# A decoder block on eight cores: 52 weight pieces rounded DRAM to DRAM in the first part, four per block pair

## The chip, the cores and the metric

One Trainium2 chip, all eight of its cores. The time is the device time of the slowest core, in microseconds (us). Each core has TensorE (PE), VectorE (DVE), ScalarE (ACT), GpSimd (POOL) and SyncE (SP), which work asynchronously and meet at semaphores, and sixteen DMA engines, on which all DMA queues run. SP and GpSimd issue DMAs in this kernel. Queue 1 (hardware) carries SP's, queue 0 (software) GpSimd's. Only GpSimd's DMAs change the type of the data on the way.

## The reference

One decoder layer over x (4 × 4096 × 1024, f32) with 256 memory tokens per batch. All is causal.

```python
h = rms_norm(x, g_mix)
rq, rk, rv, rg, sq, sk, sv = split(h @ w_in)          # 7 groups of 512 columns
ro = chunkwise_retention(rotary(rq), rotary(rk), rv)  # 4 heads, state carried over 128-token chunks
ro = rms_norm(ro) * silu(rg)
so = stick_breaking_attention(norm(sq), norm(sk), sv) # 8 heads, w = beta * prod(1 - beta)
x = x + concat(ro, so) @ w_out
x = x + softmax(norm(rms_norm(x) @ w_xq) @ xk.T) @ xv @ w_xo   # 4 heads, xk, xv from mem
x = x + square(relu(rms_norm(x) @ w_up)) @ w_down
```

## The kernel before

A core takes one batch and every other 128-token block of it as its own (odd block numbers of 32, after a shift by a block on one core of the two). It computes keys, values and the retention state for all 32 blocks, and everything else for its 16 own blocks.

**First part.** The seven groups of input weights (WIN, in the region BIGA) are loaded and rounded by GpSimd's DMAs and stay in SBUF. Then the list of `mixer_order` is run through by all engines in the same order. Two blocks (an even one, then an odd, own one) make a pair. For each block TensorE projects rk, rv, sk, sv, for an own one also rq, rg, sq. The scores (`sc`), the output (`u`) and the norm of an own block c are computed in the next pair. At `sc` TensorE waits for rkT and rqT, the transposed rotated keys and queries. VectorE rotates, SP transposes by DMA: rkT at line 1188, rqT at 1193, keys to KT at 1196, queries to sqT at 1200, the result to roT at 1204. GpSimd's queue has two things per pair: the load of the tokens two pairs ahead (line 1121, issued once TensorE is done with `sq` of the last own block), and the copy of the state Tf to bf16 (line 1156).

**The late weights.** The weights of the later projections are 52 pieces of 128 × 2048 (f32 in DRAM as `wsrc`): xk and xv 8, out 4, xq 4, xo (piece kind x2) 4, up 16, down 16. TensorE reads them from a ring of four buffers (WRING) in the part of BIGA that the input weights leave. Token tile 0 of four uses all 52, tiles 1 to 3 all but xk and xv again: 184 uses, the list CHUNKS. In its first use a piece is rounded by a DMA of GpSimd straight into the ring (`round_chunk`, line 1133). While TensorE uses it, SP writes it back to DRAM as bf16 (`wbf`, line 1247, planned by `keep_plan`). Later uses load it from `wbf` on SP (line 1255). The first four pieces are rounded when TensorE is done with the last `sq` (lines 1157 to 1159); each next one in the sweep unit behind the one that frees its buffer, waiting for TensorE and for the write back of the piece before it.

**Sweeps.** The stick-breaking attention is 288 units (`sweep_units`): tile, head pair, query block, group of up to four key blocks. TensorE makes scores, ScalarE the sigmoids, VectorE a running product and GpSimd and VectorE products with it; SP transposes the weights (line 1242), and TensorE multiplies with the values four units later. `fill_plan` puts one piece of work of the late projections in each unit, tile t of the projections beside the sweeps of tile t + 1 and on. `load_plan` says at which unit a ring buffer is filled again. Every engine walks the same plan. After unit 288 TensorE has the rest of the projections alone.

Of the kernel before, what the change touches and what calls it, by code (L numbers as in the profile page):

```python
# [24 lines left out]
LOG_GAMMA = [float(np.log1p(np.float32(-(2.0 ** (-5.0 - h))))) for h in range(4)]  # L25
GAMMA256 = [math.exp(lg * 256.0) for lg in LOG_GAMMA]
N_CHUNKS = 52
RING = 4

GROUPS = {'rk': 0, 'rv': 1, 'sk': 2, 'sv': 3, 'rq': 4, 'rg': 5, 'sq': 6}  # L30
# [7 lines left out]
def own(b):  # L38
    return b % 2 == 1
# [76 lines left out]
N_UNITS = len(UNITS)  # L116
# [42 lines left out]
PLAN = fill_plan()  # L159

CHUNKS = [(h, ('xk', 0, h)) for h in range(4)] + [(4 + c, ('xv', 0, c)) for c in range(4)]
# [10 lines left out]
def chunk_for(kind, t, n):  # L172

    if kind in ('xk', 'xv', 'dn'):
        return CHUNK_OF[kind, t, n]
    return CHUNK_OF[kind, t, n | 1]


def load_plan():

    done = {}
    for s, pieces in enumerate(PLAN):
        for p in pieces:
            done[p[:3]] = s
    loads = [[] for _ in PLAN]
    for q in range(RING, len(CHUNKS)):
        loads[min(done[CHUNKS[q - RING][1]] + 1, len(PLAN) - 1)].append(q)
    return loads


LOADS = load_plan()


def keep_plan():

    begun = {}
    for s, pieces in enumerate(PLAN):
        for p in pieces:
            if p[0] in ('op', 'xq', 'x2', 'up', 'dn') and p[1] == 0:
                begun.setdefault(chunk_for(*p[:3]), s)  # L200
    keeps = [[] for _ in PLAN]
    for q, s in begun.items():
        keeps[s].append(q)
    return keeps


KEEPS = keep_plan()
assert all(s < N_UNITS for s, qs in enumerate(LOADS) for q in qs if q < N_CHUNKS)


def build_program(at):

    nc = bass.Bass("TRN2", target_bir_lowering=False)
# [2 lines left out]
    def din(name, shape, dt):  # L216
        return nc.dram_tensor(name, list(shape), dt, kind="ExternalInput").ap()
# [4 lines left out]
    wind = din("win", [7, 128, 4096], F32)  # L222
    wsrcd = din("wsrc", [N_CHUNKS, 128, 2048], F32)
    gcolsd = din("gcols", [128, 60], F32)
# [4 lines left out]
    invfd = din("invf", [128, 64], F32)  # L229
    wbf = nc.dram_tensor("wbf", [N_CHUNKS, 128, 2048], BF16).ap()  # L230
    outd = nc.dram_tensor("out", [D, 2048], F32, kind="ExternalOutput").ap()
# [9 lines left out]
    def sem(name):  # L241
        return es.enter_context(nc.semaphore(name))
# [39 lines left out]
    A = cut.bf(4096).rearrange("p (k t) -> p k t", k=8)  # L282
    WRING = [cut.bf(2048) for _ in range(RING)]
    XQT, PT = U[:, 0:8, :], U[:, 8:16, :]
# [56 lines left out]
    pe_done, act_done, dve_done, pool_done = sem("pe_done"), sem("act_done"), sem("dve_done"), sem("pool_done")  # L341
# [1 line left out]
    win_in = [sem("win%d_in" % i) for i in range(7)]  # L343
    xt_in = [sem("xt%d_in" % i) for i in range(3)]
    rkT_in, rqT_in, skT_in, sqT_in, roT_in = (sem(n + "_in") for n in ("rkT", "rqT", "skT", "sqT", "roT"))
    kept_out = [sem("kept%d_out" % i) for i in range(N_CHUNKS)]
    ring_in = [sem("ring%d_in" % i) for i in range(RING)]
    first_in = [sem("first%d_in" % i) for i in range(RING)]

    def chunk_in(q):  # L350

        return (first_in[q % RING], 16 * (q // RING + 1)) if q < N_CHUNKS else (ring_in[q % RING], 16 * ((q - N_CHUNKS) // RING + 1))

    wk_in = [sem("wk%d_in" % i) for i in range(3)]
    x_in = [sem("x%d_in" % i) for i in range(8)]
    p_in = [sem("p%d_in" % i) for i in range(4)]
# [14 lines left out]
    for pieces in PLAN:  # L371
        for p in pieces:
            kind, t, n = p[:3]
# [30 lines left out]
    def tensor_program(pe):  # L404
# [95 lines left out]

        def weights(kind, t, n):
            q = chunk_for(kind, t, n)
            pe.wait_ge(*chunk_in(q))
            return WRING[q % RING]

        def square_sums(t, n, name, cols):
# [17 lines left out]
        def fill(p):  # L524
# [6 lines left out]
            elif kind == 'xk':  # L531
                pe.wait_ge(dve_done, at['MT'])
                w = weights(kind, t, n).rearrange("p (k n) -> p k n", k=8)
                released(p)
                for c in range(2):
# [3 lines left out]
            elif kind == 'xkn':  # L539
# [4 lines left out]
                t_.up(ins, 'xkss', n)  # L544
            elif kind == 'xv':
                w = weights(kind, t, n).rearrange("p (k n) -> p k n", k=8)
                released(p)
                for mb in range(2):
# [567 lines left out]
    def gpsimd_program(pool):  # L1116
        t_ = Tally(pool_done, at)

        def load_tokens(m):

            pool.dma_start(out=XTB[m % 3], in_=xt_v[:, :, m * 256:(m + 1) * 256]).then_inc(xt_in[m % 3], 16)

        def load_group(g):
            pool.dma_start(out=WIN[g], in_=wind[g].rearrange("p (k n) -> p k n", k=8)).then_inc(win_in[g], 16)

        def round_chunk(q):

            if q >= RING:
                kind, t, n = CHUNKS[q - RING][1]
                pool.wait_ge(pe_done, at['dn', t, n, 1] if kind == 'dn' else at[kind, t, n])  # L1130
                if kind not in ('xk', 'xv'):
                    pool.wait_ge(kept_out[CHUNKS[q - RING][0]], 16)
            pool.dma_start(out=WRING[q % RING], in_=wsrcd[CHUNKS[q][0]]).then_inc(first_in[q % RING], 16)

        t_.up(pool.memset(st[:], 0.0))
        t_.up(pool.memset(ones[:], 1.0))
        t_.up(pool.memset(Tf, 0.0), 'init')
        load_tokens(0)
        load_group(2)
        load_group(3)  # L1140
        load_tokens(1)
        load_group(0)
        load_tokens(2)
        load_group(1)
        for g in range(4, 7):
            load_group(g)
        for kind, b in order:
            if kind == 'rk' and b % 2 == 0 and b:
                if b // 2 + 2 < 16:
                    pool.wait_ge(pe_done, at['sq', b - 1])  # L1150
                    load_tokens(b // 2 + 2)
            elif kind == 'kv' and not own(b):
                pool.wait_ge(dve_done, at['T', b])
                if b:
                    pool.wait_ge(pe_done, at['u', b - 1])
                t_.up(pool.tensor_copy(out=Tb, in_=Tf), 'Tb', b + 1)  # L1156
        pool.wait_ge(pe_done, at['sq', 31])
        for q in range(RING):
            round_chunk(q)

        pool.wait_ge(dve_done, at['post', 31])
        pool.wait_ge(act_done, at['svc', 31])
        pool.wait_ge(skT_in, 16 * NB)
        pool.wait_ge(pe_done, at['u', 31])
        for i in range(2):
            t_.up(pool.memset(OMB[i][:, :, :, 0:1], 1.0), 'sweep')
        for u in range(N_UNITS):
            t, pr, i, j, nb, s0 = UNITS[u]
            pool.wait_ge(act_done, at['beta', u])
            w = WQK[u % 4][:, 0:nb * 256].rearrange("p (h b two c) -> p h b two c", h=2, two=2, c=64)[:, :, :, 1, :]  # L1170
            o = OMB[u % 2][:, 0, :, 1:1 + nb * 64].rearrange("p h (b c) -> p h b c", c=64)
            t_.up(pool.tensor_tensor(out=w, in0=w, in1=o, op=ALU.mult), 'g', u)  # L1172
            for q in LOADS[u]:
                if q < N_CHUNKS:
                    round_chunk(q)


    def sync_program(sp):
# [4 lines left out]
        for kind, b in order:  # L1183
# [13 lines left out]
            elif kind == 'sqn':  # L1197
                sp.wait_ge(dve_done, at['sqb', b])
                i = (b // 2) % 4
                sp.dma_start_transpose(out=sqT[:, b // 8, :, i * 128:(i + 1) * 128], in_=sqb).then_inc(sqT_in, 16)  # L1200
            elif kind == 'un':
                sp.wait_ge(dve_done, at['rob', b])
                i = (b // 2) % 4
                sp.dma_start_transpose(out=roT[:, b // 8, :, i * 128:(i + 1) * 128], in_=rob).then_inc(roT_in, 16)

        sp.wait_ge(pe_done, at['sq', 31])
        sp.dma_start(out=MEMT, in_=memt_v).then_inc(mem_in, 16)
        sp.wait_ge(pool_done, at['sweep'])

        def load_own(t, n):  # L1210
# [24 lines left out]
        for s, pieces in enumerate(PLAN):  # L1235
            if 0 <= s - 1 < N_UNITS:
                u = s - 1
                nb = UNITS[u][4]
                sp.wait_ge(dve_done, at['w', u, 1])
                if u >= 3:  # L1240
                    sp.wait_ge(pe_done, at['av', u - 3])
                sp.dma_start_transpose(out=WK[u % 3][:, 0:nb * 256].rearrange("p (n q) -> p n q", q=128), in_=WQK[u % 4][:, 0:nb * 256]).then_inc(wk_in[u % 3], 16)  # L1242
            for p in pieces:
                fill(p)
            for q in KEEPS[s]:
                sp.wait_ge(*chunk_in(q))
                sp.dma_start(out=wbf[CHUNKS[q][0]], in_=WRING[q % RING]).then_inc(kept_out[CHUNKS[q][0]], 16)
            for q in LOADS[s]:
                if q < N_CHUNKS:
                    continue  # L1250
                kind, t, n = CHUNKS[q - RING][1]
                sp.wait_ge(pe_done, at['dn', t, n, 1] if kind == 'dn' else at[kind, t, n])
                sp.wait_ge(kept_out[CHUNKS[q - RING][0]], 16)
                sp.wait_ge(kept_out[CHUNKS[q][0]], 16)
                sp.dma_start(out=WRING[q % RING], in_=wbf[CHUNKS[q][0]]).then_inc(ring_in[q % RING], 16)
        for k in range(8):
            sp.wait_ge(out_out[k], 16 * 4)
# [1 line left out]
    with nc.Block() as block:  # L1259
        block.tensor(tensor_program)  # L1260
        block.scalar(scalar_program)
        block.vector(vector_program)
        block.gpsimd(gpsimd_program)
        block.sync(sync_program)
# [79 lines left out]
```

## Time and profile before

| | |
|---|---|
| median of 3 runs | 2027.65 us (2020.9 to 2029.05) |
| profiled execution | 2030.38 us |
| its span, slowest core (5) | 2028.5 us; cores 1986.1 to 2028.5 |
| busy: PE, DVE, ACT, POOL | 1398.0, 1285.1, 1066.7, 399.7 us |
| queue 1, queue 0 | 198.66 MB in 46.1%, 43.00 MB in 15.4% of the engines' span |
| rounding into the ring (line 1133) | 52 DMAs of 512 KB (written), 7.6 us to landing (median) |
| write back, load from `wbf` | 44 in 6.8 us, 132 in 3.9 us |

Megabytes count what is written; a DMA that rounds f32 to bf16 reads double. "To landing" is from the issue to the last byte. A wait is idle time of an engine with what ended it. PEclk is the granted clock of TensorE as a share of 2.4 GHz. The rows are of core 5.

### The profile page before, as it was taken

The numbers are of one execution on the slowest core, as the hardware profiler recorded it, in microseconds if no ns is written. First come the engines' busy times: TensorE is split into PE (matmuls) and PEld (weight loads), VectorE is DVE, ScalarE is ACT, GpSimd is POOL, SyncE is SP. The second block draws the span as 40 slices with busy tenths as digits, with TensorE's granted clock in tenths as the row PEclk, the third lists the DMA queues.
The fourth block names the chain that finished last, engine by engine and source line by source line (L and its number), as shares of the span: only waits on it lengthen the run. The fifth ranks groups of instructions, "written<-read, shape, count | busy, mean of one in ns | idle before, by whom it ended". The sixth has DMA issues, their size and how long they took to land.

```text
span 2028.5 us, 30865 instructions; the slowest of 8 cores (1986.1 to 2028.5 us)
## 1 busy us (share of the span) xinstructions
PE 1398.0 (69%) x8300; PEld 615.9 (30%) x8300; DVE 1285.1 (63%) x2445; ACT 1066.7 (53%) x1875; POOL 399.7 (20%) x388
## 2 busy tenths in 40 slices
PE   0668888887254735566776745777877278895898
PEld 0223434433131322222222322333333123342343
DVE  4368777776456757557566867788998678332122
ACT  1214343442465676574564676776857769324432
POOL 1000000000123322232332322332423224000000
PEclk9769889998575867888888967899999589997899
DMA  9314333432377964899999754577797257563244
GB/s 143 57 26 57 41 53 53 57 51 41 77 102 137 189 91 93 136 195 141 190 185 219 180 94 77 127 143 151 169 210 152 60 111 153 149 204 110 88 146 146
DMA packets 431064, 243.63 MB, mean 120 GB/s; under 512 B 362800, under 2 KB 396592, under 8 KB 430000
## 3 DMA queue, kind: packets, MB, share of 16 engines
q1 hardware_dynamic: 405760, 198.66, 46.1%
q0 software_dynamic: 25136, 43.00, 15.4%
q8 instruction: 73, 1.20, 0.3%
q14 instruction: 95, 0.78, 0.2%
HBM read 165.04 MB, written 31.46 MB: 97 GB/s over the span
## 4 chain that ended last, share of the span: by engine, by line
PE 33%; DVE 26%; DMA 13%; ACT 12%; issue 12%; SPq 2%; DVEq 1%; ACTq 0%; POOL 0%; POOLq 0%
PE ps L409 33%; DMA s_BIGB<-s_BIGB 11%; DVE s_BIGB L840 10%; ACT s_BIGB L638 10%; DVE s_BIGB L1029 6%; DVE s_BIGB L849 2%; ACT L638 2%; DVE s_BIGA L840 2%; DVE s_BIGA L844 1%; DVE s_st L855 1%; SPq L1242 1%; SPq L1211 1%; DMA s_BIGB<-xt 1%; DMA s_BIGA<-s_BIGB 1%; DVE s_BIGB L844 1%
## 5 line engine op out<-in xcount | busy, mean ns | idle before, releaser
L638 ACT ACTIVATE s_BIGB<-ps 128x512 f32<-128x512 f32 (+4 forms) x1105 | 682.8, 689 | 410.4 <-PE ps L409 199.4
L409 PE MATMUL ps<-s_BIGA 128*128 128x512 bf16 (+1 forms) x2688 | 661.3, 400 | 39.5 <-DVE s_BIGA L844 18.1
L1029 DVE TENSOR_TENSOR_SCAN s_BIGB<-s_BIGB 128x257 bf16<-128x257 f32 (+1 forms) x576 | 416.0, 765 | 274.3 <-ACT s_BIGB L638 257.6
L1172 POOL TENSOR_TENSOR s_BIGB<-s_BIGB 128x512 bf16<-128x512 bf16 (+1 forms) x288 | 340.8, 1184 | 729.3 <-ACT s_BIGB L638 722.4
L409 PE MATMUL ps<-s_BIGA,s_BIGB 128*128 128x512 bf16 x1472 | 375.2, 414 | 126.3 <-DVE s_BIGA L844 52.4
L840 DVE TENSOR_TENSOR s_BIGB<-s_BIGB 128x512 bf16<-128x512 bf16 (+3 forms) x673 | 364.9, 582 | 5.5 <-DVE s_BIGB L840 0.5
L409 PEld LDWEIGHTS ps<-s_BIGA 128*128 128x128 bf16 x2688 | 259.4, 103 | 351.5 <-issue 102.1
L409 PE MATMUL ps<-s_BIGB,s_VV 128*64 128x128 bf16 x2176 | 131.0, 246 | 200.5 <-DMA s_BIGB<-s_BIGB 151.8
L409 PEld LDWEIGHTS ps<-s_BIGA,s_BIGB 128*128 128x128 bf16 x1472 | 148.8, 104 | 323.0 <-issue 188.8
L840 DVE TENSOR_TENSOR s_BIGB<-ps,s_BIGB 128x256 f32<-128x256 f32 (+2 forms) x176 | 89.2, 541 | 203.3 <-PE ps L409 197.7
L409 PE MATMUL ps<-s_KT,s_sqT 64*128 64x512 bf16 (+1 forms) x576 | 123.0, 418 | 136.6 <-ACT s_BIGB L638 127.5
L409 PEld LDWEIGHTS ps<-s_BIGB,s_VV 128*64 128x64 bf16 x2176 | 81.5, 120 | 274.7 <-issue 272.2
L409 PEld LDWEIGHTS ps<-s_KT,s_sqT 64*128 64x128 bf16 x576 | 32.3, 95 | 247.6 <-issue 247.1
L409 PE MATMUL ps<-s_BIGB,s_BIGA 128*128 128x512 bf16 (+1 forms) x256 | 62.6, 394 | 60.2 <-ACT s_BIGB L638 59.9
L638 ACT ACTIVATE s_BIGB<-s_BIGA 128x512 bf16<-128x512 f32 x64 | 40.3, 630 | 115.3 <-DVE s_BIGA L840 96.9
L638 ACT ACT_TABLE_LOAD x52 | 66.7, 1283 | 64.7 <-DVE s_st L849 33.6
L1156 POOL CAST s_BIGB<-s_BIGB 128x512 bf16<-128x512 f32 x16 | 9.8, 613 | 427.3 <-DVE s_BIGB L849 401.5
L638 ACT ACTIVATE s_BIGB<-ps,s_st 128x256 bf16<-128x256 f32 (+1 forms) x80 | 46.3, 586 | 87.3 <-PE ps L409 39.0
L638 ACT ACTIVATE s_BIGA<-s_BIGB 128x512 bf16<-128x512 f32 x128 | 80.7, 630 | 12.6 <-ACT s_BIGB L638 0.7
L855 DVE TENSOR_REDUCE s_st<-s_BIGB 128x8 f32<-128x512 f32 x64 | 43.9, 686 | 48.3 <-ACT s_BIGB L638 45.1
L641 ACT CAST s_BIGA<-ps 128x512 bf16<-128x512 f32 x64 | 37.6, 608 | 58.7 <-PE ps L409 58.6
L638 ACT ACTIVATE s_BIGB<-s_BIGB 128x512 f32<-128x512 f32 (+3 forms) x59 | 55.8, 969 | 22.4 <-DVE s_BIGB L846 20.1
(78 smaller groups left out, 782.0 us busy)
## 6 DMA issues: line engine op xcount, KB each, us to landing
s_BIGA<-wbf SPq DMA_DIRECT2D x132, 512.0 KB, 3.9
s_BIGA<-wsrc POOLq DMA_DIRECT2D x52, 512.0 KB, 7.6
wbf<-s_BIGA SPq DMA_DIRECT2D x44, 512.0 KB, 6.8
s_BIGB<-xt POOLq DMA_DIRECT2D x16, 512.0 KB, 7.2
s_BIGA<-xt SPq DMA_DIRECT2D x32, 256.0 KB, 5.1
out<-s_BIGA SPq DMA_DIRECT2D x32, 256.0 KB, 3.7
s_BIGA<-win POOLq DMA_DIRECT2D x7, 1024.0 KB, 46.2
s_BIGB<-s_BIGB SPq DMA_TRANSPOSE x320, 3.5
```

Source lines behind the costliest of these rows:

```text
L409: return pe.matmul(out, lhsT, rhs, start=start, stop=stop, skip_group_check=True)
L638: t_.up(act.activation(out=out, in_=in_, func=func, **kw), *name)
L641: t_.up(act.copy(out=out, in_=in_), *name)
L840: t_.up(dve.tensor_tensor(out=out, in0=in0, in1=in1, op=op), *name)
L844: t_.up(dve.tensor_scalar(out=out, in0=in0, scalar1=s1, scalar2=None, op0=op0), *name)
L849: t_.up(dve.scalar_tensor_tensor(out=out, in0=in0, scalar=s, in1=in1, op0=op0, op1=op1), *name)
L855: t_.up(dve.tensor_reduce(out=out, in_=in_, axis=AX.X, op=op), *name)
L1029: t_.up(dve.tensor_tensor_scan(out=RUN[u % 2][:, hh, 0:n + 1], data0=o[:, 0, hh, 0:n + 1], data1=o[:, 1, hh, 0:n + 1], initial=first, op0= ...
L1156: t_.up(pool.tensor_copy(out=Tb, in_=Tf), 'Tb', b + 1)
L1172: t_.up(pool.tensor_tensor(out=w, in0=w, in1=o, op=ALU.mult), 'g', u)
L1211: sp.dma_start(out=X2[:, n, :].rearrange("p (b c) -> p b c", b=4), in_=xown_v[:, n, 4 * t:4 * t + 4, 1, :]).then_inc(x_in[n], 16)
L1242: sp.dma_start_transpose(out=WK[u % 3][:, 0:nb * 256].rearrange("p (n q) -> p n q", q=128), in_=WQK[u % 4][:, 0:nb * 256]).then_inc(wk_in[ ...
```

## The change

All 52 pieces are rounded by DMAs of GpSimd from `wsrc` to `wbf`, DRAM to DRAM, in the first part: four behind the token load of each pair from block 2 on, so at the blocks 2, 4, ... 26. The pieces of the ring's first use are then loaded from `wbf` by SP like all later uses, each behind a wait on its own cast (long met), the first four after the memory load. No piece is written back. The branch in the sweeps that would cast the rest finds none left. `CAST_ORDER` puts the pieces in the order of their first use.

```diff
+CAST_ORDER = list(range(28)) + list(range(36, 44)) + list(range(28, 36)) + list(range(44, 52))
-def keep_plan():
-    ...
         def weights(kind, t, n):
             q = chunk_for(kind, t, n)
-            pe.wait_ge(*chunk_in(q))
+            pe.wait_ge(ring_in[q % RING], 16 * (q // RING + 1))
-        def round_chunk(q):
-            if q >= RING:
-                ...
-            pool.dma_start(out=WRING[q % RING], in_=wsrcd[CHUNKS[q][0]]).then_inc(first_in[q % RING], 16)
+        def round_chunk(c):
+            pool.dma_start(out=wbf[c], in_=wsrcd[c]).then_inc(cast_out[c], 16)
         for kind, b in order:
             if kind == 'rk' and b % 2 == 0 and b:
                 if b // 2 + 2 < 16:
                     pool.wait_ge(pe_done, at['sq', b - 1])
                     load_tokens(b // 2 + 2)
+                for _ in range(4):
+                    if cast < N_CHUNKS:
+                        round_chunk(CAST_ORDER[cast])
+                        cast += 1
-        pool.wait_ge(pe_done, at['sq', 31])
-        for q in range(RING):
-            round_chunk(q)
             t_.up(pool.tensor_tensor(out=w, in0=w, in1=o, op=ALU.mult), 'g', u)
-            for q in LOADS[u]:
-                if q < N_CHUNKS:
-                    round_chunk(q)
+            if u % 4 == 0 and cast < N_CHUNKS:
+                round_chunk(CAST_ORDER[cast])
+                cast += 1
         sp.dma_start(out=MEMT, in_=memt_v).then_inc(mem_in, 16)
+        for q in range(RING):
+            sp.wait_ge(cast_out[CHUNKS[q][0]], 16)
+            sp.dma_start(out=WRING[q], in_=wbf[CHUNKS[q][0]]).then_inc(ring_in[q], 16)
-            for q in KEEPS[s]:
-                sp.wait_ge(*chunk_in(q))
-                sp.dma_start(out=wbf[CHUNKS[q][0]], in_=WRING[q % RING]).then_inc(kept_out[CHUNKS[q][0]], 16)
             for q in LOADS[s]:
-                if q < N_CHUNKS:
-                    continue
                 kind, t, n = CHUNKS[q - RING][1]
                 sp.wait_ge(pe_done, at['dn', t, n, 1] if kind == 'dn' else at[kind, t, n])
-                sp.wait_ge(kept_out[CHUNKS[q - RING][0]], 16)
-                sp.wait_ge(kept_out[CHUNKS[q][0]], 16)
+                sp.wait_ge(cast_out[CHUNKS[q][0]], 16)
                 sp.dma_start(out=WRING[q % RING], in_=wbf[CHUNKS[q][0]]).then_inc(ring_in[q % RING], 16)
```

## Rows read from the trace of the kernel before

**Rows 1.** Page, part 4: the chain that ended last, by engine.
```profile
PE 33%; DVE 26%; DMA 13%; ACT 12%; issue 12%; SPq 2%; DVEq 1%; ACTq 0%; POOL 0%; POOLq 0%
```
**Rows 2.** Timeline of a steady pair: start us, us, instruction, idle before and its releaser.
```profile
399.28 0.61 POOL L1156 CAST s_BIGB<-s_BIGB 128x512 bf16<-128x512 f32 x1 [20.89 <-DVE s_BIGB L849]
...
401.42 0.89 POOL L1121 DMA_DIRECT2D s_BIGB<-xt  x1 [1.53 <-PE ps L409]
402.85 1.32 SPq L1193 DMA_TRANSPOSE s_BIGB<-s_BIGB  x1
408.99 1.89 PE L409 MATMUL ps<-s_BIGA,s_BIGB 128*128 128x512 bf16 x8 [3.09 <-DVE s_BIGB L849]
...
414.79 0.39 PE L409 MATMUL ps<-s_BIGB 128*128 128x128 bf16 x4
...
415.82 1.18 SPq L1188 DMA_TRANSPOSE s_BIGB<-s_BIGB  x1
```
**Rows 3.** GpSimd's product of line 1172, units 59 to 131, then 160 to 232.
```profile
L1172 POOL TENSOR_TENSOR s_BIGB<-s_BIGB x73: 648/1099/1553, 794.3 to 1118.4; 128x512 bf16<-128x512 bf16 x66, 128x256 bf16<-128x256 bf16 x7
...
L1172 POOL TENSOR_TENSOR s_BIGB<-s_BIGB x73: 635/1193/1566, 1249.7 to 1505.9; 128x512 bf16<-128x512 bf16 x68, 128x256 bf16<-128x256 bf16 x5
```
**Rows 4.** Landing of line 1242's transposes, 800 to 1100, then 1300 to 1500 us.
```profile
DMA to landing us min/median/max: 3.0/6.8/18.9
...
DMA to landing us min/median/max: 2.4/3.6/5.4
```
**Rows 5.** Waits, 800 to 1100 (two), then 1300 to 1500: total, times, longest.
```profile
PE ps L409 <- DMA s_BIGB<-s_BIGB: 76.8, 27, 7.5
...
ACT s_BIGB L638 <- DMA s_BIGB<-s_BIGB: 66.8, 24, 7.8
...
PE ps L409 <- DMA s_BIGB<-s_BIGB: 25.2, 22, 2.8
```
**Rows 6.** Windows: busy us PE, PEld, DVE, ACT, POOL; PEclk; DMA share; GB/s.
```profile
386.00:410.00 24.00, 20.91 (x127) 10.13 (x125) 18.22 (x50) 9.87 (x22) 1.50 (x2) 1.00 0.38 56
517.00:530.00 13.00, 2.29 (x18) 1.43 (x18) 5.42 (x23) 1.01 (x3) 0.14 (x2) 0.50 0.27 68
794.00:1118.00 324.00, 219.17 (x1297) 85.98 (x1296) 211.92 (x336) 183.88 (x297) 102.31 (x104) 0.87 1.05 178
1250.00:1506.00 256.00, 197.75 (x1292) 80.58 (x1290) 219.37 (x331) 182.75 (x295) 87.24 (x73) 0.94 0.74 154
```
**Rows 7.** Line 1172 again: units 30 to 46, then 131 to 146.
```profile
L1172 POOL TENSOR_TENSOR s_BIGB<-s_BIGB x17: 637/1098/1396, 653.9 to 722.7; 128x512 bf16<-128x512 bf16 x14, 128x256 bf16<-128x256 bf16 x3
...
L1172 POOL TENSOR_TENSOR s_BIGB<-s_BIGB x16: 636/1146/1487, 1118.4 to 1172.3; 128x512 bf16<-128x512 bf16 x14, 128x256 bf16<-128x256 bf16 x2
```
**Rows 8.** From 500 us: timeline; landing of line 1193; queue 0 in 500 to 517.
```profile
500.47 2.27 POOL L1133 DMA_DIRECT2D s_BIGA<-wsrc  x4 [1.53 <-PE ps L409]
...
501.89 2.22 SPq L1193 DMA_TRANSPOSE s_BIGB<-s_BIGB  x1
...
517.85 0.58 PE L409 MATMUL ps<-s_BIGB 128*128 128x128 bf16 x4 [18.08 <-DMA s_BIGB<-s_BIGB]
...
DMA to landing us min/median/max: 15.7/15.7/15.7
...
q0 software_dynamic: 576, 2.10, 78.0%
```
**Rows 9.** Landing of line 1204's transpose, issued at 499.4 us.
```profile
DMA to landing us min/median/max: 2.5/2.5/2.5
```
**Rows 10.** Lines 1193 and 1188, ten pairs: durations ns, first and last start; landing.
```profile
L1193 SPq DMA_TRANSPOSE s_BIGB<-s_BIGB x10: 1174/1280/1832, 197.8 to 426.6; - x10
...
DMA to landing us min/median/max: 4.7/6.0/6.8
...
L1188 SPq DMA_TRANSPOSE s_BIGB<-s_BIGB x10: 1174/1176/1177, 213.4 to 439.6; - x10
...
DMA to landing us min/median/max: 2.4/2.4/2.4
```
**Rows 11.** DMA queue 0 from 0 to 60 us: packets, MB, share.
```profile
q0 software_dynamic: 4031, 8.27, 91.6%
```

More of the change, by code:

```diff
@@ L191 @@
 LOADS = load_plan()
-def keep_plan():
[L196 to L208, printed above, removed]
 def build_program(at):
@@ L345, in build_program @@
     rkT_in, rqT_in, skT_in, sqT_in, roT_in = (sem(n + "_in") for n in ("rkT", "rqT", "skT", "sqT", "roT"))
-    kept_out = [sem("kept%d_out" % i) for i in range(N_CHUNKS)]
+    cast_out = [sem("cast%d_out" % i) for i in range(N_CHUNKS)]
     ring_in = [sem("ring%d_in" % i) for i in range(RING)]
-    first_in = [sem("first%d_in" % i) for i in range(RING)]
-    def chunk_in(q):
-        return (first_in[q % RING], 16 * (q // RING + 1)) if q < N_CHUNKS else (ring_in[q % RING], 16 * ((q - N_CHUNKS) // RING + 1))
     wk_in = [sem("wk%d_in" % i) for i in range(3)]
@@ L1124, in load_group @@
             pool.dma_start(out=WIN[g], in_=wind[g].rearrange("p (k n) -> p k n", k=8)).then_inc(win_in[g], 16)
-        def round_chunk(q):
-            if q >= RING:
[L1129 to L1132, printed above, removed]
-            pool.dma_start(out=WRING[q % RING], in_=wsrcd[CHUNKS[q][0]]).then_inc(first_in[q % RING], 16)
+        def round_chunk(c):
+            pool.dma_start(out=wbf[c], in_=wsrcd[c]).then_inc(cast_out[c], 16)
         t_.up(pool.memset(st[:], 0.0))
@@ L1146, in gpsimd_program @@
             load_group(g)
+        cast = 0
         for kind, b in order:
```

## The prediction

> **What bounds the kernel now.** I read the chain of waits first: no engine holds the kernel alone. TensorE has 33% of it, VectorE 26%, DMA 13% [rows 1]. So I read by stage. To 500 us is the first part: sixteen block pairs, the last ones 23.8 us each, in which TensorE and VectorE hand work back and forth and the only wait of TensorE is on VectorE, 3.1 us a pair ([rows 2], the matmul at 408.99). From 530 to 1740 us run the 288 sweep units with the late projections between them, and after 1740 TensorE alone. The sweeps have a fast and a slow stretch doing the same thing. Units 59 to 131 carry the projections x2, up and down of token tile 0, units 160 to 232 those of tile 1: 72 steps each. GpSimd's product, one per unit, dates them: 794.3 to 1118.4 us in the first, 1249.7 to 1505.9 in the second [rows 3]. The slow stretch is the one in which every weight piece is rounded on its first use and then kept (a second DMA). There the transpose of a unit's weights lands after 6.8 us (median, up to 18.9) instead of 3.6 [rows 4], TensorE waits 76.8 us for these transposes and ScalarE 66.8 us in 300 us, against 25.2 us of TensorE in 200 us of the fast one [rows 5], and TensorE's granted clock is 0.87 against 0.94 [rows 6]. The transposes are on the path there, and what delays them is the rounding traffic.
>
> **What the change removes.** (a) In the 72 steps all rounding and keeping DMAs go and a plain 512 KB load from DRAM takes their place, just what tile 1 has. 324.1 − 256.2 = 67.9 us gained [rows 3]. What is late next is what bounds tile 1: VectorE with its scans and products. (b) Units 30 to 46 (out and xq projections of tile 0): 653.9 to 722.7 us for 16 steps, 4.30 each; the same projections of tile 1 take 1118.4 to 1172.3 for 15, 3.59 each [rows 7]. 16 × 0.71 = 11.3 us gained. (c) Units 46 to 59 have no rounding in flight: nothing. Units 4 to 16 (xk, xv) have a piece per two units, but wait mostly for chains through ScalarE: 0 to 10 us, I take 5. (d) At 500.5 us GpSimd issues the first four pieces of the ring. The transpose of the last rotated queries (rqT, line 1193), issued 1.4 us later on SP, lands after 15.7 us and TensorE waits 18.1 us for it, to 517.85 [rows 8]. Without casts it would land in 2.5 us like the transpose before it [rows 9], at 504.4: 13.5 us gained. In the new kernel the four ring loads stand on SP behind that transpose, the last roT transpose and the memory load; they land some 15 us before unit 4 wants the first. Sum of gains: 67.9 + 11.3 + 5 + 13.5 = 98 us.
>
> GpSimd's waits for kept pieces go too; (a) and (b) hold whatever they cost. SP gains 52 ring loads with their waits on TensorE and loses 44 keeps; tile 1 already runs so. The waits on the rounded copies are long met.
>
> **What it adds.** 52 casts, DRAM to DRAM, four at a time at block 2, 4, ... 26 (thirteen pairs), directly behind the token load of the pair on GpSimd's queue. Issuing four took 2.27 us in (d) [rows 8]; GpSimd's own work of a pair, the copy of the state, ends its wait of 20.9 us just before the token load [rows 2], so the next comes some 20 us later and the issue is free. If the four filled the descriptor ring and held GpSimd, that cover of 20 us would take it.
>
> The data is not free. (d) is the trace's own picture of what every pair now gets: four pieces, and the rqT transpose 1.4 us behind. In the steady pair the token load is issued at 401.42 and rqT at 402.85 [rows 2]. Who waits for rqT: TensorE, at the first scores matmul of the next odd block, in order, with the projections sk, sv, the output u, rq, rg, sq queued behind it. That matmul stands at 414.79, 11.9 us after rqT's issue and 1.03 us before the transpose of line 1188 at 415.82 [rows 2]. Over the ten pairs from 197.8 to 426.6 us the next line-1188 transpose comes 141.3 us in sum after rqT (15.6 us in the first, 13.0 in the last) [rows 10]; less ten times 1.03, the cover is 131 us in all, 13.1 a pair.
>
> How late is rqT? Its 15.7 us in (d) came with four casts into SBUF. The token load in front of them adds what it adds today: 6.0 us to landing (median of ten) against 2.4 for line 1188, 3.6 us [rows 10]. That makes 19.3 us if a DRAM to DRAM cast is as quick as one into SBUF. The lower bound of a cast: the four took 78.0% of the engines in 17 us, 13.3 us or 3.3 each, for 0.52 MB written and double that, 1.05 MB of f32, read [rows 8]: 316 GB/s of reading. At the kernel's start the same kind of queue wrote 8.27 MB in 91.6% of 60 us [rows 11], 301 GB/s of reading. If that ceiling counts reads only, a cast stays at 3.3 us; if it counts every byte of HBM, the write of 0.52 MB makes it half as much longer, 4.9 us. I take 4.2, above the middle, since the queue is four deep and all cores do it in the same phase. Then four take 16.8 instead of 13.3 and rqT lands 19.3 + 3.5 = 22.8 us after issue. Stall: 10 × 22.8 − 131 = 97 us (62 at the low end, 10 × 25.6 − 131 = 125 at the high).
>
> The Trainium skill, page HBM Reference, section Specifications (TRN2), speaks against the change more plainly: with both cores of a pair streaming, each has about 358 GB/s of its stack. An estimate from that page: 1.57 MB read and written take 4.4 us, rqT lands after 23.6 us and the stall is 105 us. No run so far shows a cast between two places in DRAM.
>
> In the first three pairs, before 190 us, rqT goes out ahead of the token load; there the transposes behind share the queue with casts. I take 3 us for all, bounds 0 and 25. The clock: TensorE ran at 1.00 in the steady pair, and at 0.50 (1.2 GHz) in the stretch behind the stall of (d) [rows 6]. A pause of about 10 us per pair will cost some of it. If 1 us of the 10 to 11 us of TensorE behind the scores is lost per pair, that is 10 us; bounds 0 and 30. Token loads land later too, by up to the time of the casts ahead, but they are fetched almost two pairs ahead: nothing. The transposes of keys queue behind rqT, yet VectorE asks for them only after the stall: nothing more.
>
> Sum: 97 + 3 + 10 = 110 us added, 98 removed: 12 us slower. The profiled execution took 2030.4 us (span 2028.5), 2.7 over the median of 2027.65; 2030.4 + 12 − 2.7 = 2040 us.
>
> **Rivals.** (A) Casts between DRAM at the speed of those into SBUF: 62 + 3 + 5 − 98 = −28, 2000 us. For it: reading is the larger side and nothing shows writes in the way. Against: HBM must carry half again as much. The sign turns where the stall is 85 us, a cast of 3.9 us. (B) The transposes don't suffer: the engines alternate quickly enough that rqT passes, and all of the 98 us stays: 1930 us. Against it is (d), 15.7 us; for it only that rqT lands at 6.0 us with the token load in flight, so one load does not hold it to its end by much [rows 10]. (C) Much slower: a cast costs 6 us or more (the write doubles it), the four with the token load take 28 us and hold rqT for 30: 10 × 30 − 131 + 25 + 20 − 98 = +116, 2144 us; it decides from 5 us upward. (D) The gain does not come: the sweeps of tile 0 stay at 4.5 us a unit because the plain loads on SP hold its transposes as the casts did: then 79 us less is gained, 2119 us. Against: tile 1 does it at 3.56.
>
> **Chances.** Forecast (stall of rqT with casts near 4.2 us) 0.50, its own range 2020 to 2070; A 0.32; B 0.04; C 0.11; D 0.03. What a measurement here can tell from no change is 0.5%, 10 us. Below 2017: A mostly, B, a little of the forecast: 0.36. Within: 0.17. Above 2038: 0.47. Eight in ten: 1990 to 2095.
>
> **What would show it.** The last scores of the first part stand near 615 us instead of 517.85 (565 in A). Line 1193 lands after 20 to 26 us in ten pairs and TensorE waits for it 6 to 12 us each time; line 1188 stays short. The steps of units 59 to 131 take about 256 us, transposes of line 1242 land in 3.6 us there, and no wait of 18 us stands before the sweeps. Wrong would be: TensorE waiting in the first part for token loads or for skT instead; casts far from 4 us; a wait of GpSimd at its issue; units of tile 0 slower than 3.8 us.

## The result and the profile after

The changed kernel takes 2055.14 us (median of 4 runs, 2047.91 to 2078.41), the kernel before 2028.35 (2020.9 to 2029.29). The run of 2078.41 us was in a slow state, with a granted clock of 0.78 on one die, and all ratios in this text go by fast runs alone. The ratio is 1.0128 [1.0072, 1.0184]: 1.3% slower, some 26 us (15 to 37). 2040 was forecast, 12 us slower: on the right side, at under half the size, and the terms behind it come out quite differently.

The page of the changed kernel: the slowest of the cores, the chain that ended last, queue 0 (packets, MB, share of 16 engines), and the 40 slices of TensorE and of DMA.

```profile
span 2060.1 us, 30708 instructions; the slowest of 8 cores (2013.8 to 2060.1 us)
...
PE   0663757677784656277777754776877268995898
...
DMA  9349976966713566356679953577797346563244
...
q0 software_dynamic: 19312, 43.00, 14.3%
...
PE 27%; DVE 25%; DMA 19%; ACT 14%; issue 12%; SPq 1%; DVEq 1%; ACTq 0%; POOL 0%; POOLq 0%
```

In the chain, DMA has gone from 13% to 19% and TensorE from 33% to 27% [rows 1]: the kernel now waits for transfers more than before. In the slices (51.5 us each) DMA is at 9, 9, 7, 6, 9, 6, 6, 7 in the fourth to eleventh, 150 to 570 us, where the casts now are.

The same line of GpSimd as in [rows 3, 7] dates the sweeps (line 1146 now): units 30 to 46, 59 to 131, and 160 to 232.

```profile
L1146 POOL TENSOR_TENSOR s_BIGB<-s_BIGB x17: 633/1186/1397, 756.9 to 819.1; 128x512 bf16<-128x512 bf16 x14, 128x256 bf16<-128x256 bf16 x3
...
L1146 POOL TENSOR_TENSOR s_BIGB<-s_BIGB x73: 636/1274/1586, 892.6 to 1147.9; 128x512 bf16<-128x512 bf16 x66, 128x256 bf16<-128x256 bf16 x7
...
L1146 POOL TENSOR_TENSOR s_BIGB<-s_BIGB x73: 727/1125/1573, 1281.0 to 1537.6; 128x512 bf16<-128x512 bf16 x68, 128x256 bf16<-128x256 bf16 x5
```

The slow stretch is gone: units 59 to 131 take 255.3 us (324.1 before), as long as the 256.6 of tile 1. With that, everything of this sweep is late: its unit 59 began at 794.3 us and now begins at 892.6, 98 us later, and unit 131 still comes 29.5 us later. So the gain came and the first part ate more than it.

Two windows, 200 to 560 (the pairs) and 893 to 1148 (units 59 to 131). Columns as in [rows 6].

```profile
200.00:560.00 360.00, 258.38 (x1335) 117.56 (x1333) 207.73 (x547) 111.54 (x242) 39.61 (x66) 0.86 0.76 103
893.00:1148.00 255.00, 197.54 (x1296) 81.15 (x1297) 214.51 (x333) 181.76 (x296) 88.27 (x73) 0.95 0.74 154
```

In the second, the clock is 0.95 where it was 0.87, and the DMA share 0.74 where it was 1.05: these are the values of tile 1 in [rows 6]. The transposes of a unit's weights land there after 3.3 us (median), 6.8 before [rows 4].

The waits of the first part, 0 to 640 us (columns as in [rows 5]):

```profile
PE ps L387 <- DMA s_BIGB<-s_BIGB: 101.2, 12, 31.3
...
DVE s_BIGB L818 <- DMA s_KT<-s_BIGB: 16.1, 3, 7.3
```

Twelve waits of TensorE for the transpose of the rotated queries (rqT, line 1167 now), 101.2 us in all; the kernel before had one, the 18.1 us of [rows 8]. Core 5 has the most of them: the mean of the eight cores is 75.1 us (61.7 to 101.2). The longest is in an early pair. Its timeline:

```profile
149.76 7.70 SPq L1178 DMA_TRANSPOSE s_roT<-s_BIGB  x1
153.48 0.94 POOL L1099 DMA_DIRECT2D s_BIGB<-xt  x1 [4.22 <-PE ps L387]
154.41 1.97 POOL L1105 DMA_DIRECT2D wbf<-wsrc  x4
157.61 1.58 SPq L1167 DMA_TRANSPOSE s_BIGB<-s_BIGB  x1
162.01 8.43 SPq L1174 DMA_TRANSPOSE s_sqT<-s_BIGB  x1
...
196.94 0.58 PE L387 MATMUL ps<-s_BIGB 128*128 128x128 bf16 x4 [31.28 <-DMA s_BIGB<-s_BIGB]
```

Four casts go out at 154.41, rqT 3.2 us behind, and TensorE gets it at 196.94. The four casts of the pair before had been issued at 133.5, 21 us earlier, and the last of them lands only at 159.4, with the new group already in the queue. The same pair of the kernel before:

```profile
147.87 1.18 SPq L1204 DMA_TRANSPOSE s_roT<-s_BIGB  x1
150.32 1.18 SPq L1193 DMA_TRANSPOSE s_BIGB<-s_BIGB  x1
151.93 0.89 POOL L1121 DMA_DIRECT2D s_BIGB<-xt  x1 [4.56 <-PE ps L409]
```

There SP needs 1.18 us to issue the transpose of the result (to roT), and rqT goes out 1.6 us ahead of the token load. Now that issue takes 7.70 us, while the casts of the pair before are still landing, and rqT goes out 4.1 us behind the token load and behind the new casts. The other seven cores show it too: this issue takes 4.1 to 11.6 us. Only on core 4, which has the shortest, does rqT still go out ahead of the casts, and there it lands after 14.1 us; on the other seven it lands after 29.7 to 40.8. What SP's issue waits for is not shown. A late pair:

```profile
485.62 0.94 POOL L1099 DMA_DIRECT2D s_BIGB<-xt  x1 [1.57 <-PE ps L387]
486.56 2.19 POOL L1105 DMA_DIRECT2D wbf<-wsrc  x4
487.01 1.76 SPq L1167 DMA_TRANSPOSE s_BIGB<-s_BIGB  x1
...
504.27 0.49 PE L387 MATMUL ps<-s_BIGB 128*128 128x128 bf16 x4 [3.65 <-DMA s_BIGB<-s_BIGB]
504.85 1.17 SPq L1162 DMA_TRANSPOSE s_BIGB<-s_BIGB  x1
```

The same picture, but a wait of 3.65 us only. How long rqT takes, for the transpose issued at 157.6, then for the ten pairs of 230 to 560 us, then for the five of these from 425 on:

```profile
L1167 SPq DMA_TRANSPOSE s_BIGB<-s_BIGB x1: 1576/1576/1576, 157.6 to 157.6; - x1
...
DMA to landing us min/median/max: 39.1/39.1/39.1
...
L1167 SPq DMA_TRANSPOSE s_BIGB<-s_BIGB x10: 1388/1690/2497, 239.0 to 547.7; - x10
...
  PE ps L387: 65.2, 10
...
DMA to landing us min/median/max: 15.5/16.9/27.4
...
DMA to landing us min/median/max: 15.5/16.3/17.0
```

It took 6.0 us before [rows 10]. Queue 0 in the two pairs, 154 to 197 and 458 to 475 us (packets, MB, share):

```profile
q0 software_dynamic: 1194, 2.85, 80.3%
...
q0 software_dynamic: 1168, 2.62, 84.4%
```

80.3% of 43 us for 2.85 MB are 12.1 us per MB, 84.4% of 17 us for 2.62 MB are 5.5. The early group does not only stand behind a rest of the one before, which is gone 5 us later; its own transfers go at less than half the pace.

All eight cores, by the same lines: start of unit 0, and from there to unit 131, in us (each number a core's own).

| core | before: unit 0 / units 0 to 131 | after |
|---|---|---|
| 0, 1 | 531 / 560, 533 / 571 | 609 / 506, 624 / 507 |
| 2, 3 | 531 / 580, 527 / 581 | 603 / 505, 618 / 506 |
| 4, 5 | 529 / 545, 533 / 586 | 598 / 507, 644 / 504 |
| 6, 7 | 533 / 559, 526 / 563 | 605 / 505, 588 / 505 |
| mean | 530.3 / 568.0 | 611.0 / 505.7 |

On the mean of the cores: 80.7 us lost before the sweeps, 62.3 won in them, and after unit 131 916.4 and 914.1 us, the same. Core 5, which the prediction read, was the slowest of all in units 0 to 131 before (586), so it had most to win; after, it has the latest unit 0.

### The profile page after: what moved, and what is told of

The parts are those of the page before. It is cut to its first block, busy times and chain, and to the rows that moved or that the text cites. A ratio compares the mean times of both kernels' runs of the same rounds, so it can differ in the third digit from the quotient of the medians.

```text
span 2060.1 us, 30708 instructions; the slowest of 8 cores (2013.8 to 2060.1 us)
## 1 busy us (share of the span) xinstructions
PE 1395.8 (68%) x8300; PEld 615.8 (30%) x8300; DVE 1291.6 (63%) x2445; ACT 1064.5 (52%) x1875; POOL 403.9 (20%) x388
## 3 DMA queue, kind: packets, MB, share of 16 engines
q0 software_dynamic: 19312, 43.00, 14.3%
## 4 chain that ended last, share of the span: by engine, by line
PE 27%; DVE 25%; DMA 19%; ACT 14%; issue 12%; SPq 1%; DVEq 1%; ACTq 0%; POOL 0%; POOLq 0%
PE ps L387 27%; DMA s_BIGB<-s_BIGB 16%; ACT s_BIGB L616 11%; DVE s_BIGB L818 9%; DVE s_BIGB L1007 7%; DVE s_BIGA L818 2%; ACT L616 2%; DVE s_BIGA L822 2%; DVE s_BIGB L827 1%; DVE s_st L833 1%; DMA s_KT<-s_BIGB 1%; DMA s_BIGB<-xt 1%; DMA s_BIGA<-s_BIGB 1%; SPq L1219 1%; DVE s_BIGB L822 1%
## 5 line engine op out<-in xcount | busy, mean ns | idle before, releaser
L387 PE MATMUL ps<-s_BIGA 128*128 128x512 bf16 (+1 forms) x2688 | 641.6, 391 | 46.6 <-DVE s_BIGA L822 24.7
L1146 POOL TENSOR_TENSOR s_BIGB<-s_BIGB 128x512 bf16<-128x512 bf16 (+1 forms) x288 | 347.6, 1207 | 774.7 <-ACT s_BIGB L616 774.7
L387 PE MATMUL ps<-s_BIGA,s_BIGB 128*128 128x512 bf16 x1472 | 395.0, 430 | 131.5 <-DVE s_BIGA L822 52.4
L818 DVE TENSOR_TENSOR s_BIGB<-s_BIGB 128x512 bf16<-128x512 bf16 (+3 forms) x673 | 370.8, 591 | 5.5 <-DVE s_BIGB L818 0.5
L387 PEld LDWEIGHTS ps<-s_BIGA 128*128 128x128 bf16 x2688 | 255.1, 101 | 346.6 <-issue 87.2
L387 PEld LDWEIGHTS ps<-s_BIGA,s_BIGB 128*128 128x128 bf16 x1472 | 153.7, 108 | 342.0 <-issue 218.4
L387 PE MATMUL ps<-s_BIGB 128*128 128x128 bf16 x316 | 30.2, 244 | 108.4 <-DMA s_BIGB<-s_BIGB 101.2
L616 ACT ACTIVATE s_BIGA<-s_BIGB 128x512 bf16<-128x512 f32 x128 | 80.7, 630 | 12.7 <-ACT s_BIGB L616 0.8
```

What stands on the lines that cost most here:

```text
L387: return pe.matmul(out, lhsT, rhs, start=start, stop=stop, skip_group_check=True)
L616: t_.up(act.activation(out=out, in_=in_, func=func, **kw), *name)
L818: t_.up(dve.tensor_tensor(out=out, in0=in0, in1=in1, op=op), *name)
```

## The experiments

The theory after the result: casts ahead of rqT delay it; the delay is the whole loss, the freed sweeps the whole gain. Each ratio is against the kernel before on the same chip. Differences in us are between medians; the intervals of the ratios make them uncertain by some 10 us, more for the single effects.

**One cast only.** The piece numbered 0 is cast once, at block 2; every ring load reads it.

```
-                for _ in range(4):
-                    if cast < N_CHUNKS:
-                        round_chunk(CAST_ORDER[cast])
-                        cast += 1
+                if b == 2:
+                    round_chunk(0)
...
-            sp.dma_start(out=WRING[q], in_=wbf[CHUNKS[q][0]]).then_inc(ring_in[q], 16)
+            sp.dma_start(out=WRING[q], in_=wbf[0]).then_inc(ring_in[q], 16)
```

> The changed kernel with one cast instead of 52 (at block 2); every ring load reads that one rounded piece, so sizes and waits stay and the later projections multiply by the wrong weights. It is the gain alone. My theory (gain: no rounding traffic beside the sweeps, and no stall at 500 us; cost: late rqT): 98 us under the kernel before, 1930 us, 1915 to 1945; the first part at 23.8 us a pair, no wait of TensorE for line 1193's transpose over 1 us. Rival (the sweeps gain less than the traces say, and the first part costs less than it looks): 1960 to 1990.

Measured: 1957.34 us, ratio 0.9655 [0.958, 0.9729]: 71 us gained, not 98. First product, and units 59 to 131, of this kernel on core 5:

```profile
L1144 POOL TENSOR_TENSOR s_BIGB<-s_BIGB x1: 707/707/707, 520.2 to 520.2; 128x256 bf16<-128x256 bf16 x1
...
L1144 POOL TENSOR_TENSOR s_BIGB<-s_BIGB x73: 635/1251/1591, 773.3 to 1031.6; 128x512 bf16<-128x512 bf16 x66, 128x256 bf16<-128x256 bf16 x7
```

Unit 0 is 12.5 us earlier than before (term (d): 13.5), units 59 to 131 take 258.3 us. The local gains are there nearly in full on core 5; on the mean of the cores units 0 to 131 take 511.0 us, 57.0 less, unit 0 is 10.6 earlier, and from unit 131 to the end it is 916.0, as before (916.4). That is 68 us, close to the 71 measured. The forecast of 98 was read on one core.

**The casts only.** The kernel before, with 52 casts added at the same places into a scratch area; its own roundings stay.

```
             load_tokens(b // 2 + 2)
+                for _ in range(4):
+                    if extra < N_CHUNKS:
+                        pool.dma_start(out=wextra[extra], in_=wsrcd[extra]).then_inc(extra_out, 16)
+                        extra += 1
```

> The kernel before with 52 additional casts DRAM to DRAM into a scratch tensor, four per pair as in the change, their results unused. It is the cost alone. If cost and gain simply add, before + (2055 - 1930) = about 2153 us, 2135 to 2170, with TensorE waiting 60 to 100 us for the transposes of rqT before 480 us and once more 18 us at the end of the first part. Rival (part of the cost sits elsewhere, such as colder reads of the rounded pieces in the sweeps): under 2110.

Measured: 2119.84 us, ratio 1.0451 [1.0359, 1.0544]: 92 us lost, not 125. Mean of the cores: unit 0 at 607.9 (+77.6), units 0 to 131 in 567.0 (568.0). So the whole cost falls before the sweeps. −71 and +92 give +21, and +26 was measured: the intervals (15 us either way for the first, 19 for the second) leave no room for anything large beside the two.

**Behind rqT.** The casts of a pair wait until its rqT has landed.

```
+                if cast < N_CHUNKS:
+                    pool.wait_ge(rqT_in, 16 * (b // 2))
                 for _ in range(4):
```

> The changed kernel, but GpSimd waits until the pair's rqT transpose has landed before it issues the four casts. Nothing else moves: same 52 casts, same pairs, about 5 to 7 us later. If the cost is the late rqT and nothing else, its landing falls to 5 to 7 us, the waits for it go to zero and 80 to 95% of the cost is saved: 1935 to 1965 us. Against it the key transposes, with 8 us of cover, now run beside the casts: if VectorE waits for them 5 us a pair, 1990 to 2010. Rival (the load on the DMA engines or HBM costs, wherever the casts stand): 2040 or more.

Measured: 2013.5 us, ratio 0.9903 [0.9875, 0.9931]. Some 42 us of the loss go, not all; unit 0 comes at 573.2 us on the mean of the cores, 611.0 in the changed kernel. Waits of 0 to 640 us and the landing of the keys' transposes, 200 to 520:

```profile
PE ps L387 <- DMA s_BIGB<-s_BIGB: 13.3, 3, 6.1
...
DVE s_BIGB L818 <- DMA s_KT<-s_BIGB: 56.8, 10, 14.3
...
L1172 SPq DMA_TRANSPOSE s_KT<-s_BIGB x21: 1174/1177/1872, 206.8 to 515.1; - x21
...
DMA to landing us min/median/max: 2.4/7.4/22.5
```

TensorE's waits fell from 101.2 to 13.3 us. In their place VectorE waits 56.8 us for the transposes of keys, 16.1 in the changed kernel: it may not overwrite the one key buffer before the transpose has read it. So rqT's delay is the cause of this part, and one transpose later in the queue is the next thing that the same casts hold.

**Two key buffers on top of that**, each with its own semaphore.

```
-    skb = cut.bf(512)
+    skb = [cut.bf(512), sb('skb2', [128, 512], BF16)[:]]
...
-                if k == 'sk' and b:
-                    dve.wait_ge(skT_in, 16 * b)
+                if k == 'sk' and b > 1:
+                    dve.wait_ge(skT_in[b % 2], 16 * (b // 2))
```

> The kernel with the casts behind rqT (e3), and the buffer of the scaled keys ahead of their transpose twice, so that VectorE waits for the transpose before last. In e3 VectorE waits 48.8 us for this transpose (9 times, up to 14.3). If that is e3's remaining cost over the kernel with one cast: 1965 to 1975 us. If something else is late right behind it (sqT, rkT, the token load): 1990 to 2010.

Measured: 1978.17 us, ratio 0.9742 [0.9701, 0.9783]. The waits of 0 to 530 us:

```profile
POOL wbf L1108 <- DMA s_BIGB<-s_BIGB: 160.2, 12, 17.0
...
PE ps L388 <- DMA s_BIGB<-s_BIGB: 18.0, 7, 4.8
...
DVE s_BIGB L821 <- DMA s_KT<-s_BIGB: 0.8, 1, 0.8
```

The wait for keys is gone (0.8 us) and some 35 us with it. GpSimd waits 160.2 us in front of the casts, and still unit 0 comes at 524.9 us on the mean of the cores, 5 us behind the kernel with one cast (519.7).

**From block 6.** The first two groups are left for later pairs, where a pair lasts longer.

```
-                    if cast < N_CHUNKS:
+                    if b >= 6 and cast < N_CHUNKS:
```

> The changed kernel with the thirteen groups of four casts at the blocks 6 to 30 instead of 2 to 26: off the two shortest pairs, where the trace shows a backlog from one group to the next and one wait of 31 us. My theory: that wait goes, two pairs without a token load get a wait of 0 to 4 us each: 20 to 30 us under the changed kernel, 2025 to 2035 us. Rival (the early pairs are not special, each group costs the same wherever it is): 2050 to 2060.

Measured: 2036.46 us, ratio 1.0023 [0.9979, 1.0067], some 19 us better than the changed kernel; the two intervals only just stay apart. Unit 0 comes at 581.0 us on the mean of the cores, 30 earlier. Core 5, waits of 0 to 590 us:

```profile
PE ps L387 <- DMA s_BIGB<-s_BIGB: 49.5, 10, 9.5
```

The wait of 31.3 us is gone, the longest is 9.5. So the early stall hangs on the first groups, which follow each other at 21 us; that the former one is still landing when the next comes is seen in the trace, but not shown to be all of it.

**Two a pair.** `range(4)` becomes `range(2)`; what is left (22 pieces) goes one per four units into the sweeps, as the loop there already does.

> The changed kernel with two casts per pair instead of four: 30 in the first part, the other 22 one in every fourth sweep unit. My theory (a transpose is late by what stands in the cast queue, and free up to its cover of 12 to 14 us): with half the queue rqT lands after 9 to 12 us and TensorE hardly waits; 22 casts beside the sweeps, with no write back, cost 10 to 20 us. 1980 to 1995 us. Rival (cost goes with the number of casts in the first part, 98 us for 52): 1957 + 56 + 15 = 2028.

Measured: 1976.65 us, ratio 0.9746 [0.9709, 0.9782]. rqT of this kernel:

```profile
L1167 SPq DMA_TRANSPOSE s_BIGB<-s_BIGB x16: 1173/1290/2235, 114.0 to 500.0; - x16
...
  PE ps L387: 4.8, 1
...
DMA to landing us min/median/max: 2.4/10.9/13.6
```

On core 5 it lands within about the cover of 13.1 us a pair and is waited for once, at the end of the first part, where the kernel with one cast has the same 4.8 us. Unit 0 comes at 520.6 us (mean), as without casts (519.7); the 22 pieces left cost the sweeps 527.4 − 505.7 = 22 us. Halving the group takes nearly all of 80 us away: what lands within the cover costs nothing, and only what lies beyond it is paid.

**Half rows.** Each piece as two transfers of [128, 1024]. The 52 pieces, contiguous on both sides, had been 832 packets in all, 32,768 bytes each; now they are 13,312 of 2,048 bytes.

```
-            pool.dma_start(out=wbf[c], in_=wsrcd[c]).then_inc(cast_out[c], 16)
+            for half in (slice(0, 1024), slice(1024, 2048)):
+                pool.dma_start(out=wbf[c][:, half], in_=wsrcd[c][:, half]).then_inc(cast_out[c], 16)
```

> The changed kernel with each piece cast in two DMAs of half rows (1024 columns), so that the rows cannot be merged: descriptors of 2 KB written instead of one of 32 KB per engine. If rqT waits for the queue to drain, whatever the size of its packets: 2045 to 2065 us, rqT lands as late as now. If the one large descriptor is what blocks the 256-byte packets of a transpose: rqT lands 5 us or more earlier and the time falls to 2000 to 2030. If small descriptors are slower in DRAM: over 2075.

Measured: 2018.85 us, ratio 0.9924 [0.9889, 0.9959], some 36 us better than the changed kernel with the same bytes in the same places. Queue 0, waits of 0 to 640 us, and rqT's landing, on core 5:

```profile
q0 software_dynamic: 32624, 43.00, 15.6%
...
PE ps L387 <- DMA s_BIGB<-s_BIGB: 37.1, 11, 7.9
...
DMA to landing us min/median/max: 2.4/15.0/19.8
```

The casts themselves keep the engines slightly longer (15.6% against 14.3%), yet rqT's worst landing is 19.8 us where it was 39.1, and TensorE's waits are 37.1 us where they were 101.2. On the mean of the cores these waits go from 75.1 to 35.3 us and unit 0 from 611.0 to 575.1. So not only the amount in the queue counts but also the size of its packets. The gain is made in the crowded early pairs: in the second one SP issues the transpose to roT in 3.4 us and rqT goes out ahead of the token load again, and lands after 16.5 us. In the last five of the ten pairs rqT lands after 14.0 to 17.2 us, hardly sooner than in the changed kernel (15.5 to 17.0).

**The rest.** Three more kernels combine these.

> The changed kernel with the four casts of a pair one at a time: behind the landing of rqT, of the even block's keys, of rkT, and behind the copy of the state. All 52 are still in the first part. My theory: one cast of some 3 us in the queue makes a transpose at most 3 to 5 us late, inside every cover (keys 8 us, rqT 12): no wait over 2 us, the first part 5 to 15 us longer than with one cast alone, 1965 to 1980 us. Rival (DMA engines or HBM are full beside the first part): 2000 or more.

Each cast on its own, three behind a transpose of the pair (rqT, keys, rkT) and one behind the copy of the state: ratio 0.98 [0.9745, 0.9855], median 1999.99 us, short of what was expected. Unit 0 is at 548.3 us on the mean, 25 us earlier than with four in a bunch behind rqT (573.2). On core 5 it comes 22.8 us after that of the kernel with one cast; the waits added there for rqT (4.1 us) and for keys (12.1) are shorter than that, and what makes up the rest is open.

> Casts behind rqT, two key buffers (e8) and each piece cast in two half rows (e6). The kernel with one cast stands at 1957, e8 at 1978. If the small descriptors let the transposes between them, as e6 against the changed kernel says (37 us of waits for rqT instead of 101), the rest of e8's cost halves: 1963 to 1972 us. If e6 gained by something that two key buffers and the later start already give: 1975 to 1982.

Half rows on top of two key buffers: 1976.21 us, ratio 0.9732 [0.9673, 0.9791], the same as without (1978.17). Once the casts stand behind rqT, smaller packets no longer help. In the trace the first part is even longer with them: unit 0 at 538.4 us on the mean against 524.9, and rqT of the ten pairs lands after 12.6 us (median, core 5) against 7.2; why is not shown.

> The four casts of a pair one at a time (e7), with two key buffers and half rows. If a single cast in the queue stays under every cover: first part within 5 us of the one with one cast, 1960 to 1968 us, the best with all 52 in the first part. If e7's extra waits on GpSimd (four landings a pair) hold the copy of the state, as its longer first part (sweeps from 543 us) may mean: 1975 to 1990.

Spread, with two key buffers and half rows: 1982.4 us, ratio 0.977 [0.9707, 0.9834]; unit 0 at 541.7 us. Four in a bunch behind rqT, with the same buffers and half rows, had 538.4: spreading gives nothing there, and the times can't be told apart.

> As e9, with two casts per pair in the first part (30) and 22 in every fourth sweep unit. The first part should then cost nothing (sweeps begin at 517 to 522 us), and what stays is the 22 casts beside the sweeps: e5 has 267.6 us for units 59 to 131 against 258.3 with one cast. 1965 to 1975 us. Rival (in the sweeps small descriptors from GpSimd cost its own products): 1980 or more.

Two a pair behind rqT, two key buffers, half rows: 1972.0 us, ratio 0.9699 [0.9642, 0.9756], the fastest that rounds every piece. Unit 0 at 515.0 us, units 0 to 131 in 524.9. Its interval overlaps with those of the other three near 1977; what can be said is 3% under the kernel before, and some 4% under the changed one.

## Why the prediction was right or wrong

**Slower, by this mechanism: right.** rqT is late behind the casts, TensorE waits for it in each of the ten pairs, and the first part loses more than the sweeps give back. Removing the wait (behind rqT) and adding the casts alone show both.

**Units 59 to 131, (a), 67.9 us: right on its core.** 324.1 → 255.3, 68.8 us. **(b), 11.3 us: too much.** 68.8 → 62.2 us, 6.6. **(c), 5 us: right**, 66.6 → 60.4, 6.2. **(d), 13.5 us: right in size**, 12.5 without casts. Units 0 to 131 together 81.3 against 84.2 foreseen.

**The sum of gains, 98 us: too high, and the step that failed is a silent one.** The steps were read on core 5, the slowest, and its gain taken as the kernel's. On the mean of the cores units 0 to 131 took 568.0 us, on core 5 585.7, on its neighbour core 4 545; after, they all take 504 to 507. The casts of before had cost the cores unequally. Core 5 alone also takes longer from unit 131 on in the kernel with one cast (920.2 against 910.1), the mean does not; which of its waits makes that up was not found. 71 us came of 98.

**rqT's stall in the ten pairs, 97 us: mis-sized, 65.2.** The term was 22.8 us to landing, from a cast of 4.2. It landed after 16.9 (median), 15.5 to 17.0 in the later five. The ten landings add up to 199 us where 228 was foreseen; less the cover of 131 that is 68, so the cover was read rightly and the price of a cast was not. 49 of the 65 us fall in the first five pairs. The four casts issued at 458.9 us on core 5, then those at 236.9:

```profile
L1105 POOL DMA_DIRECT2D wbf<-wsrc x4: 493/494/510, 458.9 to 460.3; - x4
...
DMA to landing us min/median/max: 7.6/10.6/13.9
...
L1105 POOL DMA_DIRECT2D wbf<-wsrc x4: 493/494/510, 236.9 to 238.4; - x4
...
DMA to landing us min/median/max: 17.2/21.9/25.3
```

For the late four, queue 0 was busy for 84.4% of 17 us, 14.3 us with the token load among them: 2.9 us each if the load costs what a cast does, 3.6 if it cost nothing. That is rival A's price (3.3 at most into SBUF [rows 8]); the write does not show. The early four take up to 25.3 us, and core 4 had issued its own at 236.4, the last of them landing after 24.0. (Each core's times count from its own first instruction, so this takes the cores to have started together.) In the changed kernel the last of a group lands after 13.9 to 15.6 us where core 4 was not casting, and mostly after 21 to 26 where both issued within some 8 us. That is not a matter of early and late alone: at about 353 us cores 0 and 1 issued 2.1 us apart and their last casts landed after 20.8 and 24.7 us, while on cores 6 and 7, 13.8 us apart, it was 14.8 and 14.2. The Trainium skill, page HBM Reference, section Specifications (TRN2), gives a core about 358 GB/s with both cores of a pair streaming, an estimate of 4.4 us for a cast of 1.57 MB. The late four went quicker than that; that the early ones did not goes with core 4's casts as a coincidence seen in the trace, and no run here keeps two cores apart. One price for all pairs was the error in any case.

**The first three pairs, 3 us (0 to 25): wrong, 38.6.** This is the step that failed by most. I reasoned that rqT goes out ahead of the token load, and priced nothing for what the group before leaves in the queue. In the first and the third of these pairs it did go out ahead, and landed after 2.4 us. In the second SP was held for 7.70 us at the transpose before it, so that rqT went out behind the next group and landed after 39.1. These pairs last 21 to 22 us, and a group takes 21 to 26 when both cores cast, so that the next comes on top of it, and goes at half the pace. From one rqT to that three pairs on it is 120.3 us, before 81.7; 31.3 are the one wait. On six of the other cores the longest wait of the first 240 us is 22.8 to 33.0 us, on core 4 two make 10.9. That the stall is not backlog alone is seen from half rows too: the same bytes at the same places, and no wait over 7.9 us. How much of it the place behind the casts, the packets, the backlog and the neighbour's casts each make was not separated.

**The clock, 10 us (0 to 30): 21.7 at the most.** The ten pairs take 339.5 us against 252.6; 86.9 less 65.2 of waiting leaves 21.7. In 480 to 510 us TensorE's granted clock is 0.89, where a steady pair had 1.00 [rows 6], and eight matmuls of 128x512 that took 1.89 us [rows 2] take 2.62:

```profile
480.00:510.00 30.00, 23.26 (x118) 10.49 (x117) 18.07 (x49) 9.12 (x22) 3.74 (x6) 0.89 0.76 114
...
493.15 2.62 PE L387 MATMUL ps<-s_BIGA,s_BIGB 128*128 128x512 bf16 x8 [3.09 <-DVE s_BIGB L827]
```

How much of the 21.7 is the clock and how much other transposes that are late was not separated, so the term itself is neither shown nor refuted.

**Keys, "nothing more": nearly, and only for this kernel.** Of the 16.1 us that VectorE waits for them, 6.2 come after the first cast, in one wait. Their cover was TensorE's stall. With the stall gone they cost 48.8 us (130 to 560 us of the kernel behind rqT). GpSimd's issue, the token loads and the ring loads on SP cost nothing: in all kernels GpSimd had time to spare, 160.2 us in one.

**The sum.** Foreseen on core 5: −98 + 110 = +12. Found there: −81.3 in the units, +110.8 before unit 0 ((d)'s gain is in it), +2.1 at the end, +31.6. As single effects in time: −71 and +92. Against these the gain was 27 us too high and the cost (110) 18 too high, and the two errors took most of each other away: that the forecast came as near as it did is luck. On core 5 itself, where the terms were read, the cost was too low: 65.2 + 38.6 + 21.7 = 125.5 us, the ten pairs 32 too dear, the first three 36 too cheap, and the clock, with whatever else is in its 21.7, 12 too cheap.

## What to carry to other kernels

A gain or a loss read on the slowest core is that core's: look at the same lines on all cores before adding it up. A queue of large transfers costs a short transfer behind it nothing while it drains within its cover, and everything from there on, so half the group in each period can cost almost none of the whole; and what one period leaves in the queue comes on top of the next, most where the periods are short: it can hold up the issue of the short transfers too, so that one which used to go out ahead of the next group goes out behind it. When a stall is removed, look for the next short transfer in the same queue (here the keys) and give its buffer a twin at once.

## What the runs showed of the hardware

Casting DRAM to DRAM was no slower than casting into SBUF: the last of four landed 13.9 to 15.6 us after issue, 15.2 for the four into SBUF at 500 us of the kernel before. Where the neighbour core cast within some 8 us it was 21 to 26 mostly, a coincidence in the trace that no run takes apart.

The issue of a transpose on SP took 1.18 us with nothing in its way, and up to 12.2 us in the first part of the changed kernel (core 5).

A piece contiguous on both sides became one packet of 32,768 bytes per DMA engine. The same bytes in packets of 2,048 shortened the waits of TensorE for transposes on another queue from 101.2 to 37.1 us on core 5 (75.1 to 35.3 on the mean of the cores) and the kernel by some 36. The Trainium skill, page DMA: Bandwidth & Descriptors, section Queues, rings and completion order, says that each engine takes turns between its queues packet by packet, finishing one before it switches. By that rule a transpose would wait for a whole large packet each time. The changed kernel with half rows agrees; with the casts behind rqT and two key buffers smaller packets gained nothing (1976.21 against 1978.17 us), so no run here shows the turns by themselves.
